# Another order of VectorE, ScalarE and SyncE work round the five-product loop of a diffusion block

## The chip, the cores and the metric

One Trainium2 chip (trn2); the kernel runs on one core. The metric is the device time of one execution in microseconds, the median of some runs. A profiled execution gives every instruction's start and duration on TensorE (PE), its weight loads (PEld), VectorE (DVE), ScalarE (ACT), GpSimd (POOL), and the DMA issues of SyncE's queue (SPq).

## The reference, cut to what matters

One layer of a diffusion backbone on 1024 latent tokens and 256 context tokens, width 1024, fp32: a mixer (long convolutions, neighbourhood attention, a recurrent scan), its output projection, and then the feed-forward part. The change lies in and before the latter:

```python
x = x + gt_m * rmsnorm(y, g_mix_post[l])
h = rmsnorm(x, g_ffn_pre[l]) * (1.0 + sc_f) + sh_f
x = x + gt_f * rmsnorm(swiglu(h, ffn_w_gu[l], ffn_w_down[l]), g_ffn_post[l])

def swiglu(h, w_gu, w_down):
    g, u = jnp.split(h @ w_gu, 2, axis=-1)
    return (jax.nn.silu(g) * u) @ w_down
```

The hidden width is 2816, 22 tiles of 128 (FT = 22); the tokens are two halves of 512; the width is 8 tiles of 128 (KT = 8).

## The kernel before, in words

Each fp32 matrix is split in two parts that TensorE takes: a rounded head (`w_hi`, written by ScalarE, L866) and a rest (`w_lo = raw - w_hi`, GpSimd, L1352). A product is head x head, head x rest, rest x head. Weights come as 512 KB tiles through two `raw` buffers, loaded by SyncE's queue. Every engine has its own program, written out by hand, and runs it in order; they meet in semaphores. A wait on SyncE therefore holds every DMA that stands behind it.

**Norms.** At the end of the output projection ScalarE copies each product to `yo` and squares the second half's into `sq1` (L1181, L1182). VectorE adds the squares up (L2082 for the second half), a product with ones sums over features (`sum_over_features`, L2579), VectorE scales it (L1977), ScalarE takes the root (`root`, L1187), VectorE the reciprocal (L1982). Number 2 is the norm of the second half's projection, number 3 that of its new x1. `add_mixed` (L1992, L1994) makes x1 from it and from x, which TensorE turns (`x_turns`, L2589); ScalarE squares x1 (L1200), VectorE adds the squares (L2002) and writes u1 (L2103).

**Gate stage** (L2635, L2638). Job f of 22 multiplies gate weight tile f with the first half's inputs in two parts: `first_half(f, 0)`, which ScalarE copies to `st1` (`first_copy`, L1228), and `first_half(f, 1)`, to which VectorE adds that copy (`first_sum`, L2040). Both results go to DRAM (`p1_store` L749, `cg_store` L754), and `first_sum(f)` waits until store f-2 has landed. The second part of job f waits for first sum f-2. SyncE's loop has for each f: `gate_dma(f + 2)`, the stores. Between the jobs the second half's inputs are made: `input_sums` and `input_rests` on VectorE (L2048 to L2061), heads on ScalarE (L1234, L1236).

**Five-product loop** (L2671, L2674). For each of 22 tiles five products of 12 matmuls give gate and up values of both halves from sums of weights (`pair_sums`, L2072 to L2077; heads L1250; rests L1468), with the stored parts loaded back (`first_dma`, L777, L779). The gated values of the first (`act_d[0]`) and the second half (`act_d[1]`) go to DRAM (L784).

**Down stage** (L2695, L2699). Job i of 22 multiplies row tile i of the down weights with a0 of the first half: `rows_dma` (L744) loads the weights, `act0_dma` (L791) a0 into one of two buffers of `a0f`; ScalarE rounds both (`head_of` L866, `act0_head` L1270), VectorE makes the rest a0l (L2161). `act1_dma` (L800) loads a1 into one of four buffers; its head and rest (L1277, L2164) are kept for the second half's products, which follow. x1 of the first half, which was stored before the gate stage, is loaded back (L835) into memory that the loop had used. SyncE's waits are these:

```python
def rows_dma(i):
    sp.wait_ge(lo_done, J_DN + i - 1)
...
def act0_dma(i):
    if i >= 2:
        sp.wait_ge(a0_lo, A0_LO0 + i - 1)
    sp.wait_ge(a_out[0], A_OUT0 + 16 * (i + 1))
```

Here `lo_done` counts GpSimd's weight rests, and `a0_lo` VectorE's rests a0l. ScalarE rounds the weights of job i+2 when job i is done.

Of the kernel before, what the change touches and what calls it, by code (L numbers as in the profile page):

```python
# [164 lines left out]
def program(nc, A, out):  # L165
    ctx = ExitStack()
    with ctx:
# [366 lines left out]
        def _(sp):  # L534
# [271 lines left out]
            for f in range(FT):  # L806
                if f + 2 < FT:
                    gate_dma(f + 2)
                else:
                    rows_dma(f + 2 - FT)  # L810
                p1_store(f)
                if f:
                    cg_store(f - 1)
                if f == FT - 2:
                    pair_dma(0)
            pair_dma(1)
# [3 lines left out]
            for u in range(FT):  # L820
                if 1 <= u < FT - 1:
                    first_dma(u + 1)
                if u + 2 < FT:
                    pair_dma(u + 2)
                if u:
                    act_store(u - 1, 1)
                act_store(u, 0)
                if u in (2, 3):
                    act0_dma(u - 2)
            act_store(FT - 1, 1)  # L830
# [3 lines left out]
            sp.wait_ge(prod, PROD0 + NP * FT)  # L834
            sp.dma_start(x1h[0][:].rearrange("p k n -> p (k n)"), x1_d).then_inc(x1_ld, 16)  # L835
            for i in range(FT):
                if i + 2 < FT:
                    rows_dma(i + 2)
                    act0_dma(i + 2)
                    act1_dma(i + 2)  # L840
                else:
                    raw_dma(i % 2, J_DN + i + 2, src_d(i + 2 - FT))

# [16 lines left out]
        def _(act):  # L860
# [377 lines left out]
            def pair_head(u, r):  # L1238

                if u:  # L1240
                    act.wait_ge(prod, PROD0 + NP * (u - 1) + r + 1)
                elif r == 4:
                    act.wait_ge(p1_out[0], P1_OUT0 + 16 * FT // 2)
                if r == 3:
                    act.wait_ge(raw2_ld[u % 2], RAW2_LD0 + 32 * (u // 2 + 1))
                    src = raw2[:, u % 2, 1, HALF:D]
                else:
                    act.wait_ge(s_ok, S_OK0 + 4 * u + (1, 3, 2, 0, 4)[r])
                    src = (s3, s2, s1, None, s4)[r][:]
                act.activation(whi[r][:], src, ACT.Copy).then_inc(wh_ok, 1)  # L1250
# [21 lines left out]
            def act1_head(i):  # L1272

                act.wait_ge(a1_ld[i % 4], A1_LD0 + 16 * (i // 4 + 1))
                if i == 0:
# [3 lines left out]
            chain = {3: lambda: root(2), 5: lambda: x1_squares(1, range(3)), 6: lambda: x1_squares(1, range(3, 6)),  # L1279
                     7: lambda: x1_squares(1, range(6, 8)), 9: lambda: root(3), 13: lambda: input_sums(0),  # L1280
                     15: lambda: input_sums(1), 16: lambda: input_sums(2), 18: lambda: input_sums(3)}
# [5 lines left out]
            for r in range(NP):  # L1287
                pair_head(0, r)
# [11 lines left out]
            for i in range(FT):  # L1300
                if i:
# [3 lines left out]
                act1_head(i)  # L1305
# [42 lines left out]
        def _(pool):  # L1348
# [121 lines left out]
            for f in range(FT):  # L1470
                rest_of(J_PRE + f)
            for u in range(FT):
                for r in range(NP):
                    pair_rest(u, r)
# [7 lines left out]
        def _(dve):  # L1482
# [541 lines left out]
            dve.nop().then_inc(n_sum, 1)  # L2024
            rstd_of(1)
            for k in range(KT + 1):
                if k < KT:
                    ffn_input(k)
                if k:
# [48 lines left out]

            link(dve.tensor_tensor(dsh[:], mod[:, 24:28, 0], mod[:, 28:32, 0], ALU.subtract))
            for k in range(1, KT):  # L2080
                dve.wait_ge(acc_free, E_OUT + KT + k + 3)
                link(dve.tensor_tensor(nrm[:], sq1[:, 0, :] if k == 1 else nrm[:], sq1[:, k, :], ALU.add))  # L2082
            dve.nop().then_inc(n_sum, 1)
            first_sum(0)
            first_sum(1)
            variance_of(2)
            inverse_root(2)
            first_sum(2)
            for k in range(KT):
                add_mixed(1, k)  # L2090
                if k in (1, 4, 6):
                    first_sum((1, 4, 6).index(k) + 3)
# [4 lines left out]
            first_sum(6)  # L2097
            first_sum(7)
            variance_of(3)
            inverse_root(3)  # L2100
            first_sum(8)
            for k in range(KT):
                dve.scalar_tensor_tensor(u1[:, k, :], x1h[1][:, k, :], affn[:, k:k + 1], rstd[:], ALU.mult, ALU.mult).then_inc(u_ok, 1)  # L2103
                if k == 4:
                    first_sum(9)
            input_sums(0)
            first_sum(10)
            input_sums(1)
            input_rests(0)
            first_sum(11)  # L2110
            input_sums(2)
            first_sum(12)
            input_rests(1)
            first_sum(13)
            input_sums(3)
            first_sum(14)
            input_rests(2)
            first_sum(15)
            input_rests(3)
            for f in range(16, FT - 1):  # L2120
                first_sum(f)
            pair_sums(0)
            first_sum(FT - 1)
# [34 lines left out]
            for i in range(FT):  # L2158
# [4 lines left out]
                dve.wait_ge(a1_hi, A1_HI0 + i + 1)  # L2163
                dve.tensor_tensor(a_lo[:, i, :], a1f[:, i % 4, :], a_hi[:, i, :].bitcast(F32), ALU.subtract).then_inc(a1_lo, 1)  # L2164
# [10 lines left out]
            dve.wait_ge(x1_ld, X1_LD0 + 16)  # L2175
# [34 lines left out]
        def _(pe):  # L2210
# [431 lines left out]
            for f in range(FT):  # L2642
                first_half(f, 0)
                if f == 2:
                    sum_over_features(2, nrm)
                if f == 8:
                    sum_over_features(3, nrm)
                if f in (4, 5, 6):
                    x_turns(range(2 * f + 3, 2 * f + 4))
                first_half(f, 1)  # L2650
                if f in (4, 5):
                    x_turns(range(2 * f + 4, 2 * f + 5))
# [151 lines left out]
```

## Time and profile before

| what | us |
|---|---|
| median of 3 runs (1439.48 to 1440.91) | 1439.52 |
| the profiled execution | 1437.32 |
| its span, first to last instruction | 1435.5 |
| TensorE busy | 1355.0 |
| VectorE busy | 950.1 |
| GpSimd busy | 597.2 |
| ScalarE busy | 574.7 |

Busy times are sums over the span. Matmuls are pipelined, so a busy TensorE is one that is not waiting, not one at its peak. The mean granted clock of TensorE was 0.984 of 2.4 GHz.

### The profile page before, as it was taken

How to read it: one execution, taken by the hardware profiler on the slowest of the kernel's cores; microseconds unless marked ns; L12 is line 12 of the kernel's file. 1: busy time of each engine (PE TensorE's matmuls, PEld its weight loads, DVE VectorE, ACT ScalarE, POOL GpSimd, SP SyncE). 2: the span in 40 equal slices, each digit the busy share in tenths (PEclk: the TensorE clock that was granted, in tenths of full speed). 3: DMA queues.
4: the chain of work that ended last, by engine and by line, in shares of the span. 5: the costliest groups of instructions: out<-in, count | busy, mean ns of one | idle time of the engine just before them, and what ended most of it. 6: DMA issues, size and time to landing. Idle time of an engine off the chain costs nothing.

```text
span 1435.5 us, 19346 instructions
## 1 busy us (share of the span) xinstructions
PE 1355.0 (94%) x7489; PEld 1104.6 (77%) x7489; DVE 950.1 (66%) x1230; ACT 574.7 (40%) x954; POOL 597.2 (42%) x333
## 2 busy tenths in 40 slices
PE   5999999999998999999998888999999979999997
PEld 1589667899987888888776666888888868887886
DVE  6764657894955888547888437777777745567522
ACT  5662644321314777734443432323333223443221
POOL 3353122061335555384343336555454514444442
PEclk9999999999999999999999999999999999999999
DMA  9852111414113445443454474455454355542342
GB/s 336 309 172 74 49 44 30 132 30 132 54 35 101 134 134 148 133 140 124 144 172 144 141 226 140 141 168 153 141 176 145 119 190 178 203 158 70 115 131 85
DMA packets 219478, 195.73 MB, mean 136 GB/s; under 512 B 12995, under 2 KB 179281, under 8 KB 219003
## 3 DMA queue, kind: packets, MB, share of 16 engines
q1 hardware_dynamic: 217395, 187.51, 41.6%
q10 hardware_dynamic: 1992, 6.99, 1.3%
q8 instruction: 59, 0.97, 0.3%
q14 instruction: 32, 0.26, 0.1%
HBM read 160.88 MB, written 33.98 MB: 136 GB/s over the span
## 4 chain that ended last, share of the span: by engine, by line
PE 72%; DVE 15%; ACT 4%; DMA 3%; issue 2%; POOL 1%; SPq 0%; DVEq 0%; ACTq 0%
PE ps L2671 13%; PE ps L2386 12%; PE ps L2218 7%; PE ps L2674 6%; PE ps L2391 6%; PE ps L2695 5%; PE ps L2223 3%; PE ps L2699 2%; DMA raw<-in_ffn_w_gu 2%; PE ps L2549 2%; PE ps L2526 1%; PE ps L2487 1%; PE ps L2404 1%; PE ps L2635 1%; DVE t_lo L2059 1%
## 5 line engine op out<-in xcount | busy, mean ns | idle before, releaser
L1352 POOL TENSOR_TENSOR w_lo<-raw,w_hi 128x1024 fp32r<-128x1024 f32 x84 | 208.3, 2480 | 298.1 <-ACT w_hi L866 298.1
L2671 PE MATMUL ps<-t_hi,whi 128*128 128x512 f32 x440 | 172.2, 391 | 8.6 <-DVE ym L2134 7.2
L1372 POOL TENSOR_TENSOR w_lo<-raw,w_hi 128x1024 fp32r<-128x1024 f32 x21 | 88.5, 4218 | 220.3 <-ACT w_hi L1011 220.3
L866 ACT ACTIVATE w_hi<-raw 128x1024 fp32r<-128x1024 f32 x84 | 89.0, 1059 | 219.4 <-PE ps L2223 81.6
L2671 PE MATMUL ps<-t_lo,whi 128*128 128x512 f32 x440 | 171.9, 391 | 0.0
L1468 POOL TENSOR_TENSOR wlo<-wsum,whi 128x512 fp32r<-128x512 f32 x88 | 123.7, 1409 | 113.2 <-ACT whi L1250 113.2
L2386 PE MATMUL ps<-ha_hi,w_hi 128*128 128x512 f32 (+2 forms) x432 | 163.5, 379 | 3.1 <-ACT p_hy L1018 2.8
L2386 PE MATMUL ps<-ha_lo,w_hi 128*128 128x512 f32 (+2 forms) x432 | 161.2, 373 | 0.0
L2674 PE MATMUL ps<-t_hi,wlo 128*128 128x512 f32 x440 | 118.2, 391 | 0.0
L1250 ACT ACTIVATE whi<-wsum 128x512 fp32r<-128x512 f32 x88 | 55.5, 633 | 148.8 <-PE ps L2674 118.1
L2671 PEld LDWEIGHTS ps<-t_hi,whi 128*128 128x128 f32 x440 | 82.9, 188 | 27.5 <-DVE ym L2134 8.4
L2391 PE MATMUL ps<-ha_hi,w_lo 128*128 128x512 f32 (+2 forms) x432 | 98.9, 371 | 0.0
L2674 PEld LDWEIGHTS ps<-t_hi,wlo 128*128 128x128 f32 x440 | 83.1, 189 | 17.4
L2671 PEld LDWEIGHTS ps<-t_lo,whi 128*128 128x128 f32 x440 | 82.9, 188 | 17.2
L2386 PEld LDWEIGHTS ps<-ha_hi,w_hi 128*128 128x128 f32 x432 | 81.7, 189 | 17.2 <-issue 3.2
L2635 PE MATMUL ps<-hb_hi,w_hi 128*128 128x512 f32 x176 | 73.4, 417 | 19.4 <-DVE st L2040 17.9
L2386 PEld LDWEIGHTS ps<-ha_lo,w_hi 128*128 128x128 f32 x432 | 81.7, 189 | 10.2
L2391 PEld LDWEIGHTS ps<-ha_hi,w_lo 128*128 128x128 f32 x432 | 80.0, 188 | 10.1
L2161 DVE TENSOR_TENSOR a0l<-a0f,a0h 128x512 fp32r<-128x512 f32 x20 | 47.7, 2386 | 53.9 <-ACT a0h L1270 53.9
L2695 PE MATMUL ps<-a0h,w_hi 128*128 128x512 f32 x176 | 69.4, 394 | 7.5 <-DVE a0l L2161 7.5
L2635 PE MATMUL ps<-hb_lo,w_hi 128*128 128x512 f32 x176 | 71.2, 404 | 0.0
L2218 PE MATMUL ps<-a_hi,w_hi 128*128 128x512 f32 x176 | 69.3, 394 | 0.0
(348 smaller groups left out, 2977.8 us busy)
## 6 DMA issues: line engine op xcount, KB each, us to landing
raw<-in_ffn_w_gu SPq DMA_DIRECT2D x66, 512.0 KB, 5.5
raw<-in_ffn_w_down SPq DMA_DIRECT2D x38, 512.0 KB, 3.7
ada1x<-in_ada_w SPq DMA_DIRECT2D x32, 512.0 KB, 4.0
raw<-in_w_in SPq DMA_DIRECT2D x22, 512.0 KB, 4.0
act_d<-ab SPq DMA_DIRECT2D x44, 256.0 KB, 2.4
ada<-in_ada_w SPq DMA_DIRECT2D x4, 2048.0 KB, 21.8
raw<-in_w_out SPq DMA_DIRECT2D x16, 512.0 KB, 3.8
p_d<-st SPq DMA_DIRECT2D x22, 256.0 KB, 2.8
```

The costliest lines, as they stand in the source:

```text
L866: act.activation(w_hi[:, b, :], raw[:, b, :], ACT.Copy).then_inc(hi_done, 1)
L1250: act.activation(whi[r][:], src, ACT.Copy).then_inc(wh_ok, 1)
L1352: pool.tensor_tensor(w_lo[:, b, :], raw[:, b, :], w_hi[:, b, :].bitcast(F32), ALU.subtract).then_inc(lo_done, 1)
L1372: pool.tensor_tensor(w_lo[:, b, :], raw[:, b, :], w_hi[:, b, :].bitcast(F32), ALU.subtract).then_inc(llo, 1)
L1468: pool.tensor_tensor(wlo[r][:], src, whi[r][:].bitcast(F32), ALU.subtract).then_inc(wl_ok, 1)
L2218: pe.matmul(dst, w_hi[:, b, k * P:(k + 1) * P], x, start=start and i_ == 0 and n == 0, stop=False)
L2386: pe.matmul(dst, w_hi[:, b, k * P:(k + 1) * P], x[:, k, a:z], start=k == 0 and n == 0, stop=False)
L2391: ins = pe.matmul(dst, w_lo[:, b, k * P:(k + 1) * P], ha_hi[:, k, a:z], start=False, stop=k == KT - 1)
L2635: pe.matmul(dst, w_hi[:, b, k * P:(k + 1) * P], x[:, k, :], start=k == 4 * s and x is hb_hi, stop=False)
L2671: pe.matmul(dst, whi[r][:, j * P:(j + 1) * P], x[:, j, :], start=j == 0 and x is t_hi[r], stop=False)
L2674: ins = pe.matmul(dst, wlo[r][:, j * P:(j + 1) * P], t_hi[r][:, j, :], start=False, stop=j == 3)
L2695: pe.matmul(ps[:, m, :], w_hi[:, b, m * P:(m + 1) * P], x[:, b, :], start=i == 0 and x is a0h, stop=False)
```

## The change

It changes orders, not the work: (1) five of the seven adds of `sq1` go before and into the first half's input loop, into `yacc` instead of `nrm`; (2) products with ones, turns, roots and squares stand at lower job numbers on TensorE and ScalarE; (3) VectorE does its norm, input sums and rests at lower numbers of first sums, and first sum f+1 follows where f followed; (4) SyncE stores sum f-2 in round f, no longer f-1, and loads the first pairs' weights in rounds 15 and 17; (5) ScalarE and GpSimd make the first pair's heads and rests in the last gate jobs, with one more wait for `c_eva`; (6) a0 tiles 2 and 3 are loaded in the last round of the five-product loop, and in the down stage SyncE loads a0 tile i+4 behind a1 tile i+2; (7) the 2 MB reload of x1 is cut into four, in rounds 4, 6, 8 and 10; (8) the a1 heads and rests lag by one round. In the diff lines without a sign are context.

```diff
--- before.py
+++ after.py
@@ -809,11 +809,11 @@
                 p1_store(f)
-                if f:
-                    cg_store(f - 1)
-                if f == FT - 2:
-                    pair_dma(0)
-            pair_dma(1)
+                if f >= 2:
+                    cg_store(f - 2)
+                if f in (15, 17):
+                    pair_dma((f - 15) // 2)
+            cg_store(FT - 2)
             first_dma(0)
...
@@ -824,22 +824,28 @@
                     act_store(u - 1, 1)
-                act_store(u, 0)
                 if u in (2, 3):
                     act0_dma(u - 2)
+                if u == FT - 1:
+                    act0_dma(2)
+                    act0_dma(3)
+                act_store(u, 0)
             act_store(FT - 1, 1)
...
             sp.wait_ge(x1_out, X1_OUT0 + 16)
-            sp.wait_ge(prod, PROD0 + NP * FT)
-            sp.dma_start(x1h[0][:].rearrange("p k n -> p (k n)"), x1_d).then_inc(x1_ld, 16)
             for i in range(FT):
...
                     rows_dma(i + 2)
-                    act0_dma(i + 2)
                     act1_dma(i + 2)
+                    if i + 4 < FT:
+                        act0_dma(i + 4)
                 else:
                     raw_dma(i % 2, J_DN + i + 2, src_d(i + 2 - FT))
+                if i in (4, 6, 8, 10):
+                    c = (i - 4) * KT * HALF // 8
+                    sp.dma_start(x1h[0][:].rearrange("p k n -> p (k n)")[:, c:c + KT * HALF // 4],
+                                 x1_d[:, c:c + KT * HALF // 4]).then_inc(x1_ld, 16)
 
...
@@ -1241,6 +1247,7 @@
                     act.wait_ge(p1_out[0], P1_OUT0 + 16 * FT // 2)
+                    act.wait_ge(c_eva, C_EVA0 + FT - 1)
                 if r == 3:
...
@@ -1276,16 +1283,19 @@
 
-            chain = {3: lambda: root(2), 5: lambda: x1_squares(1, range(3)), 6: lambda: x1_squares(1, range(3, 6)),
-                     7: lambda: x1_squares(1, range(6, 8)), 9: lambda: root(3), 13: lambda: input_sums(0),
-                     15: lambda: input_sums(1), 16: lambda: input_sums(2), 18: lambda: input_sums(3)}
+            chain = {1: lambda: root(2), 3: lambda: x1_squares(1, range(1)), 4: lambda: x1_squares(1, range(1, 4)),
+                     5: lambda: x1_squares(1, range(4, 8)), 6: lambda: root(3), 10: lambda: input_sums(1),
+                     11: lambda: input_sums(2), 12: lambda: input_sums(3)}
             for f in range(FT):
...
                 first_copy(f)
-            for r in range(NP):
-                pair_head(0, r)
+                if f == 9:
+                    input_sums(0)
+                if f >= 19:
+                    for r in ((0, 1, 2), (3,), (4,))[f - 19]:
+                        pair_head(0, r)
             for u in range(FT):
...
@@ -1297,12 +1307,13 @@
                 gate_silu(u, 1)
-            for i in range(FT):
-                if i:
+            for i in range(FT + 1):
+                if 0 < i < FT:
                     head_of(J_DN + i + 1)
...
                         act0_head(i + 1)
-                act1_head(i)
+                if i:
+                    act1_head(i - 1)
             for n, m in enumerate(M_LAST[1::2]):
...
@@ -1469,9 +1480,13 @@
                 rest_of(J_PRE + f)
+                if f >= 20:
+                    for r in ((0, 1, 2), (3, 4))[f - 20]:
+                        pair_rest(0, r)
             for u in range(FT):
-                for r in range(NP):
-                    pair_rest(u, r)
+                if u:
+                    for r in range(NP):
+                        pair_rest(u, r)
                 if u in (1, 2):
...
@@ -2022,10 +2037,20 @@
             dve.nop().then_inc(n_sum, 1)
+            def mixed_squares(ks):
+                for k in ks:
+                    dve.wait_ge(acc_free, E_OUT + KT + k + 3)
+                    link(dve.tensor_tensor(yacc[:], sq1[:, 0, :] if k == 1 else yacc[:], sq1[:, k, :], ALU.add))
+            mixed_squares(range(1, 4))
             rstd_of(1)
...
                     ffn_input(k)
+                if k in (1, 2):
+                    mixed_squares(range(k + 3, k + 4))
                 if k:
...
@@ -2076,51 +2101,46 @@
 
+            mixed_squares(range(6, KT))
+            dve.nop().then_inc(n_sum, 1)
             link(dve.tensor_tensor(dsh[:], mod[:, 24:28, 0], mod[:, 28:32, 0], ALU.subtract))
-            for k in range(1, KT):
-                dve.wait_ge(acc_free, E_OUT + KT + k + 3)
-                link(dve.tensor_tensor(nrm[:], sq1[:, 0, :] if k == 1 else nrm[:], sq1[:, k, :], ALU.add))
-            dve.nop().then_inc(n_sum, 1)
             first_sum(0)
-            first_sum(1)
             variance_of(2)
             inverse_root(2)
-            first_sum(2)
+            first_sum(1)
             for k in range(KT):
...
                 if k in (1, 4, 6):
-                    first_sum((1, 4, 6).index(k) + 3)
+                    first_sum((1, 4, 6).index(k) + 2)
                 if k >= 4:
...
             dve.nop().then_inc(n_sum, 1)
-            first_sum(6)
-            first_sum(7)
+            first_sum(5)
             variance_of(3)
             inverse_root(3)
-            first_sum(8)
+            first_sum(6)
             for k in range(KT):
...
                 if k == 4:
-                    first_sum(9)
+                    first_sum(7)
             input_sums(0)
+            first_sum(8)
+            input_sums(1)
+            first_sum(9)
+            input_rests(0)
+            input_sums(2)
             first_sum(10)
-            input_sums(1)
-            input_rests(0)
+            input_rests(1)
+            input_sums(3)
             first_sum(11)
-            input_sums(2)
+            input_rests(2)
             first_sum(12)
-            input_rests(1)
-            first_sum(13)
-            input_sums(3)
-            first_sum(14)
-            input_rests(2)
-            first_sum(15)
             input_rests(3)
-            for f in range(16, FT - 1):
+            for f in range(13, FT):
                 first_sum(f)
-            pair_sums(0)
-            first_sum(FT - 1)
+                if f == 18:
+                    pair_sums(0)
 
...
@@ -2155,13 +2175,14 @@
                 dve.tensor_tensor(ab[1][:], th1[:], c22[:], ALU.mult).then_inc(a_ok, 1)
-            for i in range(FT):
+            for i in range(FT + 1):
                 if i and i + 1 < FT:
...
                                       ALU.subtract).then_inc(a0_lo, 1)
-                dve.wait_ge(a1_hi, A1_HI0 + i + 1)
-                dve.tensor_tensor(a_lo[:, i, :], a1f[:, i % 4, :], a_hi[:, i, :].bitcast(F32), ALU.subtract).then_inc(a1_lo, 1)
+                if i:
+                    dve.wait_ge(a1_hi, A1_HI0 + i)
+                    dve.tensor_tensor(a_lo[:, i - 1, :], a1f[:, (i - 1) % 4, :], a_hi[:, i - 1, :].bitcast(F32), ALU.subtract).then_inc(a1_lo, 1)
             for n, m in enumerate(M_LAST[0::2]):
...
@@ -2172,7 +2193,7 @@
             inverse_root(4)
-            dve.wait_ge(x1_ld, X1_LD0 + 16)
+            dve.wait_ge(x1_ld, X1_LD0 + 64)
             for k in range(KT):
...
@@ -2641,15 +2662,15 @@
                 first_half(f, 0)
-                if f == 2:
-                    sum_over_features(2, nrm)
-                if f == 8:
+                if f == 1:
+                    sum_over_features(2, yacc)
+                if f in (3, 4):
+                    x_turns(range(2 * f + 6, 2 * f + 7))
+                first_half(f, 1)
+                if f in (2, 3, 4):
+                    x_turns(range(2 * f + 7, 2 * f + 8))
+                if f == 5:
                     sum_over_features(3, nrm)
-                if f in (4, 5, 6):
-                    x_turns(range(2 * f + 3, 2 * f + 4))
-                first_half(f, 1)
-                if f in (4, 5):
-                    x_turns(range(2 * f + 4, 2 * f + 5))
 
...
```

## Rows read from the trace of the kernel before

**Rows 1.** The page: TensorE's busy time, share, instructions.

```profile
PE 1355.0 (94%) x7489; PEld 1104.6 (77%) x7489; DVE 950.1 (66%) x1230; ACT 574.7 (40%) x954; POOL 597.2 (42%) x333
```

**Rows 2.** Stretches: start:end, length, busy us (instructions), granted clock, DMA share, GB/s.

```profile
697.20:853.00 155.80, 132.09 (x552) 105.10 (x552) 102.51 (x110) 55.48 (x79) 52.04 (x21) 0.95 0.49 153
853.00:1162.20 309.20, 301.94 (x1321) 248.81 (x1322) 233.15 (x263) 96.86 (x157) 157.58 (x112) 0.99 0.48 148
1162.20:1180.70 18.50, 11.02 (x49) 8.81 (x47) 4.60 (x5) 4.87 (x8) 2.73 (x2) 0.90 0.76 278
1180.70:1291.20 110.50, 110.46 (x481) 91.43 (x482) 63.11 (x43) 41.66 (x62) 47.82 (x20) 0.99 0.54 182
```

**Rows 3.** Timeline of TensorE: start, duration, line, operation, in brackets idle time before.

```profile
728.22 0.63 PE L2589 MATMUL ps<-ident,xr 128*128 128x128 f32 x4 [2.31 <-DVE x1b L1994]
...
788.10 0.80 PE L2635 MATMUL ps<-hb_hi,w_hi 128*128 128x512 f32 x1 [6.03 <-DVE st L2040]
...
865.47 0.50 PE L2671 MATMUL ps<-t_hi,whi 128*128 128x512 f32 x1 [3.91 <-DVE ym L2134]
```

**Rows 4.** Waits in the gate stage: us in total, times, longest.

```profile
ACT w_hi L866 <- DMA raw<-in_ffn_w_gu: 31.0, 8, 4.5
...
PE ps L2635 <- DVE st L2040: 17.9, 4, 6.2
```

**Rows 5.** Timeline of SyncE's queue and ScalarE, jobs 1 to 3.

```profile
714.68 0.34 SPq L754 DMA_DIRECT2D cg_d<-st  x1
715.07 1.01 SPq L560 DMA_DIRECT2D raw<-in_ffn_w_gu  x1
...
719.88 1.06 ACT L866 ACTIVATE w_hi<-raw 128x1024 fp32r<-128x1024 f32 x1 [4.50 <-DMA raw<-in_ffn_w_gu]
```

**Rows 6.** Timeline of VectorE, second half: root, square sum, input sums, rests.

```profile
721.49 3.35 DVE L1982 RECIPROCAL rstd<-nrm 128x512 f32<-128x512 f32 x1 [5.63 <-ACT nrm L1187]
724.88 0.69 DVE L2040 TENSOR_TENSOR st<-st,ps 128x512 f32<-128x512 f32 x1
...
751.05 1.28 DVE L2040 TENSOR_TENSOR st<-st,ps 128x512 f32<-128x512 f32 x2 [0.24 <-DVE nrm L2002]
...
773.66 0.75 DVE L2050 SCALAR_TENSOR_TENSOR tsum<-u,mod,tsum 128x512 f32<-128x512 f32 x1
...
782.55 4.23 DVE L2059 TENSOR_TENSOR t_lo<-tsum,t_hi 128x512 fp32r<-128x512 f32 x4 [2.03 <-ACT t_hi L1234]
```

**Rows 7.** Stretches of low granted clock, columns as in rows 2.

```profile
865.90:869.30 3.40, 3.40 (x10) 2.61 (x9) 0.84 (x2) 0.00 (x0) 0.58 (x1) 0.55 0.02 5
784.00:790.80 6.80, 2.70 (x6) 2.15 (x7) 6.76 (x11) 1.29 (x3) 0.43 (x1) 0.52 0.24 66
828.30:835.20 6.90, 5.73 (x14) 4.48 (x15) 1.86 (x4) 0.74 (x2) 0.00 (x0) 0.53 0.69 213
```

**Rows 8.** Timeline of SyncE's queue and ScalarE at the turn.

```profile
1165.87 0.38 SPq L835 DMA_DIRECT2D x1a<-x_d  x1
...
1176.57 1.06 ACT L866 ACTIVATE w_hi<-raw 128x1024 fp32r<-128x1024 f32 x1 [7.98 <-DMA raw<-in_ffn_w_down]
```

**Rows 9.** Timeline of ScalarE, GpSimd, VectorE and SyncE's queue, one down job.

```profile
1187.89 1.06 ACT L866 ACTIVATE w_hi<-raw 128x1024 fp32r<-128x1024 f32 x1 [6.61 <-PE ps L2699]
1188.86 0.61 ACT L1270 ACTIVATE a0h<-a0f 128x512 fp32r<-128x512 f32 x1
...
1189.03 2.40 POOL L1352 TENSOR_TENSOR w_lo<-raw,w_hi 128x1024 fp32r<-128x1024 f32 x1 [6.21 <-ACT w_hi L866]
...
1189.50 2.48 DVE L2161 TENSOR_TENSOR a0l<-a0f,a0h 128x512 fp32r<-128x512 f32 x1 [4.92 <-ACT a0h L1270]
...
1191.46 0.33 SPq L744 DMA_DIRECT2D raw<-in_ffn_w_down  x1
1192.01 0.32 SPq L791 DMA_DIRECT2D a0f<-act_d  x1
```

**Rows 10.** SyncE's loads of row tiles, by their line: time to landing.

```profile
DMA to landing us min/median/max: 3.4/3.7/11.4
```

## The prediction

> **What bounds the kernel now.** I read first the engines' busy time on the page, then a table of stretches. TensorE is busy for nearly the whole span [rows 1], so a gain must come from its idle or slow time. The stretches [rows 2] are the gate stage (22 jobs of 24 matmuls), the five-product loop, the turn into the down stage, and that stage's other 20 jobs. TensorE is idle for 155.80 - 132.09 = 23.7 us in the gate stage, 7.3 in the loop, 7.5 at the turn and nothing in the 110.5 us after it. The single waits are in the timeline [rows 3]: three of 6.0, 4.6 and 6.2 us in the gate stage, the first of which stands there, for the first sums of VectorE (L2040). The waits [rows 4] total 17.9 us for them and show the ring behind: ScalarE waits 31.0 us for weights. In one turn of that ring [rows 5] SyncE's store of sum 0 goes out at 714.68, only then the weight load at 715.07, and ScalarE rounds at 719.88; the square root queued behind that rounding lets VectorE idle 5.63 us [rows 6]. Each of the three is also followed by a stretch at a granted clock near 0.5, the level of 1.2 GHz [rows 7]: TensorE is busy for 2.70, about 2.7 and 5.73 us in them and loses half of that, 5.6 us.
>
> **Gate stage.** Without idle and slow time it takes 155.8 - 23.7 - 5.6 = 126.5 us. The new order asks SyncE for a sum one job older before each weight load, so the ring opens. It brings waits of its own. I went through VectorE's new list with its own durations:
> - Five of seven adds of squares go ahead of the loop. They partly fill waits, but three stand before the first variance: all-SBUF adds beside a GpSimd rounding. The stage starts 1.0 us later (bounds 0 and 3), and 0.5 us of today's small waits for the last rounded inputs stays.
> - The second-half sum (L2579), now in job 1, needs the last two adds: 0.5 us (0 to 2.3).
> - The reciprocal of that root should end near 713 instead of 724.8. From 724.88 to 751.05, 26.2 us, VectorE never waits [rows 6]; the same eight adds of x1, squares and three sums follow now, with other overlaps: I take 25 (23 to 26), so the last square sum is ready at 738. TensorE, which asks for it in job 5 instead of job 8, is there at 698.2 + 5 x 5.44 + 2.72 and some 3.8 of small items, 732. It waits 6 us (3 to 7), and the clock falls for 1.7 (0 to 2.9). VectorE's variance then waits for the rest of job 5, since first sum 5 stands ahead of it.
> - Behind that come four rounds of input sums and rests with a first sum each. A round is four sums of 0.75, rests of 4.2 and 0.7, and 0.7 for the first sum [rows 6]: 8.6 us against 5.44 of a job. It is ahead by less than that costs, and ScalarE, which stops for the sums before its copies, delays jobs 13 and 14: 3.5 us (0 to 8).
>
> Together 126.5 + 1.0 + 0.5 + 0.5 + 6 + 1.7 + 3.5 = 139.7, against 155.8: **-16.1 us** (-26 to -6).
>
> **First pair.** Its weights, heads and rests move before the gate stage's end, so the pair loop starts with full buffers: the 3.91 us wait at 865.47 [rows 3] goes, with the 1.7 us that the slow stretch behind it costs (half of 3.4) [rows 7]: **-5.6 us** (-3.9 to -7). The extra wait of ScalarE for sum 20 is over by then, and costs nothing: that sum is due a job earlier. The loop's other 7.3 - 3.9 = 3.4 us of waits, in the next two rounds, stay, as the GpSimd rests (L1352) stay beside the pair sums.
>
> **Turn to the down stage.** Now the 2 MB reload of x1 (L835) goes out at 1165.87 ahead of row tile 2 (L744), and ScalarE gets that tile at 1176.57 [rows 8]. After it, row tile 2 goes out at the same time with only 0.75 MB around it: landed after some 4.5 us, rounded, its activation's rest ready 12.4 us after the loop's end, with TensorE there at 10.9. Job 2 then starts 12.5 instead of 18.5 us after the loop.
>
> **SyncE's new order in the down loop.** This decides. In each round SyncE issues row tile i+2, a1 tile i+2, then a0 tile i+4. The last waits for the rest a0l(i+2) (L2161), as a0f has two buffers. Everything behind it waits too: row tile i+3 is the next DMA, and its raw buffer had been free for a job's time. Today [rows 9] tile i+2 and a0f i+2 wait for rest and a0l of job i, about a job earlier. Read one round from there: ScalarE rounds the weights at 1187.89, starts a0h at 1188.86 (0.97 later), VectorE a0l at 1189.50 (0.64 later), which takes 2.48 beside GpSimd's rest (L1352). SyncE issues a0f 0.03 after its end at 1191.98. In the new order the row tile goes next, 0.41 later, lands after L, and 0.02 later the next rounding starts. So the round closes on itself, without TensorE: 0.97 + 0.64 + 2.48 + 0.03 + 0.41 + 0.02 = 4.55 us + L. L today is 3.4 at least, 3.7 in the median [rows 10]; with 256 KB just ahead I take 3.9 (3.4 to 4.4). **A round is 8.45 us (7.95 to 8.95) where TensorE needs 5.44.** Eighteen row tiles, 3 to 20, are behind such a wait: 152.1 us from a0l(2) to a0l(20). The four quarters of the x1 reload, 512 KB each, go out in four of these rounds ahead of the row tile: 1.5 us each (0 to 2), 6 in all. Job 20 starts 12.4 + 152.1 + 6 = 170.5 us after the loop, job 21 ends 10.9 later, at 181.4. Today that is 18.5 + 110.5 = 129.0 [rows 2]. **+52.4 us** (+37 to +66); the six saved at the turn are in it.
>
> What is late next: nothing in SyncE's other duties is, since the a1 loads have four buffers. The lag of one of the a1 roundings is covered, as VectorE is idle for most of a round; at the end one more a_lo stands before VectorE's copies: +0.5 (0 to 1).
>
> On L, the Trainium skill has a price: "DMA: Bandwidth & Descriptors" (Anatomy of one DMA) gives some 2.0 us fixed plus the bytes at 436 GB/s, 3.2 us for a row tile; it was fitted on GpSimd's queue, and this trace's smallest is 3.4. By it the round would be 7.75 us, the change 12.6 us less, and the time 1458.
>
> **The sum.** -16.1 - 5.6 + 52.4 + 0.5 = +31.2. The profiled execution took 1437.3 (its span is 1.8 shorter); the median is 1439.5, 2.2 above. So 1468.5 for the profiled one and **1470.7 for the median, 2.2% slower**.
>
> **Rivals.**
> - *Faster: the row tiles arrive in time.* For it: the tile issued at 1191.46 lands 3.7 later, at 1195.2, and is wanted two jobs after 1187.89, at 1198.8, so it has 3.6 us to spare today; TensorE never waits there, and the bytes are unchanged. Then all gains stand: job 2 to 21 take 20 x 5.44 after 12.5, 121.3 for 129.0, -7.7; with -21.7 and +0.5 it gives 1410.6. Against it: the wait is in the queue whatever the engines do. It decides from the point where 18 rounds cost 31.2 us less than I say: a round under 6.7 us, L under 2.2, and no row tile landed in under 3.4. Chance 0.08.
> - *The clock falls in the down loop.* TensorE would be idle 3.0 of 8.45 us in each round. For: the waits of 3.91 and 6.03 were followed by a clock near 0.5 [rows 3, 7]; against: the one of 2.31 at 728.22 was not, and 3.0 lies between. If a slow stretch is 3.4 us, a job takes 7.1 and still fits the round, which is why I charge nothing. Only if the clock stays low for most of the loop does a job take 10.9: 18 x 2.4 = +44, 1514. Chance 0.04. "TensorE: Matmul & The Clock Gate" of the Trainium skill (HAM oscillation) states that waits of a few us for DMA in every round make the clock fall in every round; by that each job starts slow, and the round hides it still.
> - *The gate stage wins nothing.* VectorE's list, not the ring, is the limit: waits for sums of 20 us come back in other places. 1487. Chance 0.06.
> - *As forecast*: 0.82.
>
> The change may also not do what it says at the turn: if row tile 2 is late in spite of the smaller reloads, the 6 us saved there are lost, 1477, inside the range.
>
> **Numbers.** Slower holds the forecast, the clock and the empty gate stage, less 0.03 for a forecast whose every bound errs low: 0.89; faster 0.09; same 0.02, where same is within 0.2%, what a measurement can tell. The range: round at 7.95 and no cost of the quarters is -15, a gate stage without its two larger waits -10; not both in full: 1452. The upper end, L at 4.4, quarters at 2, small clock losses and a gate gain of 6: 1489.
>
> **What would show it.** In the down loop SyncE's row loads come every 8 to 9 us, each right behind an a0f load that waits for a0l L2161; ScalarE's w_hi waits for row DMA in some 18 rounds; TensorE idles some 3 us before each job, 50 in all. In the gate stage one wait of 3 to 7 us for VectorE's last square sum in job 5, and the stage at about 140 us. The loop starts without the 3.9 us wait. It is wrong if the row loads keep 5.4 us.

## The result and the profile after

The changed kernel takes 1479.22 us in the median (1478.04 to 1483.6) beside 1439.67 for the kernel before on the same chip: 1.0278 times as long, 95% interval 1.0256 to 1.03. The forecast was 1470.7, inside a range of 1452 to 1489. The profiled execution took 1478.04 us, with a span of 1476.2 against 1435.5.

From the page of the changed kernel: TensorE's busy time, which answers to [rows 1], the chain that ended last by engine, and ScalarE's roundings of weights.

```profile
PE 1372.9 (93%) x7489; PEld 1113.6 (75%) x7489; DVE 954.9 (65%) x1230; ACT 574.2 (39%) x954; POOL 596.0 (40%) x333
...
PE 65%; DVE 17%; DMA 6%; ACT 4%; issue 3%; SPq 1%; POOL 0%; DVEq 0%; ACTq 0%
...
L872 ACT ACTIVATE w_hi<-raw 128x1024 fp32r<-128x1024 f32 x84 | 88.9, 1058 | 254.7 <-DMA raw<-in_ffn_w_down 131.7
```

The last of these already has the cause in it: ScalarE spends 131.7 us waiting for the down weights. The stretches of the changed kernel, cut at the same events as [rows 2]: the gate stage, the five-product loop, the turn, the rounds from job 2 to job 20, the last two jobs, and what is behind the down stage.

```profile
697.30:837.30 140.00, 130.85 (x552) 105.28 (x553) 103.46 (x107) 58.99 (x84) 58.82 (x26) 0.95 0.57 174
837.30:1140.40 303.10, 299.83 (x1321) 247.67 (x1320) 229.88 (x261) 93.06 (x151) 149.72 (x107) 1.00 0.49 151
1140.40:1153.20 12.80, 11.16 (x50) 8.94 (x49) 4.05 (x4) 2.73 (x4) 2.37 (x1) 1.00 0.41 138
1153.20:1314.60 161.40, 117.86 (x432) 90.59 (x433) 54.64 (x37) 38.76 (x56) 42.59 (x18) 0.88 0.40 135
1314.60:1327.20 12.60, 12.58 (x48) 10.06 (x48) 7.29 (x6) 4.90 (x9) 4.97 (x2) 0.86 0.31 92
1327.20:1476.20 149.00, 135.83 (x643) 112.67 (x642) 67.00 (x61) 39.57 (x48) 56.50 (x23) 0.96 0.31 99
```

| stretch | before | after | measured | forecast |
|---|---|---|---|---|
| gate stage | 155.8 | 140.0 | -15.8 | -16.1 |
| five-product loop | 309.2 | 303.1 | -6.1 | -5.6 |
| turn and down stage | 129.0 | 186.8 | +57.8 | +52.4 |
| rest | 144.3 | 149.0 | +4.7 | +0.5 |
| sum | | | +40.6 | +31.2 |

The down stage is told by the waits in it; the rows are engine, what waited and for what, then us in total, times and longest.

```profile
ACT w_hi L872 <- DMA raw<-in_ffn_w_down: 131.7, 20, 8.7
DVE a0l L2181 <- ACT a0h L1277: 114.7, 20, 7.8
...
PE ps L2716 <- DVE a0l L2181: 45.2, 18, 5.0
```

These three make a circle. ScalarE rounds a0 (a0h) behind the row tile's weights, VectorE's rest a0l waits for a0h, the next a0f load waits for a0l, and the next row tile stands behind that load in SyncE's queue. One turn of it, in the timeline of SyncE's queue, ScalarE and VectorE, to be held against [rows 9]:

```profile
1161.42 0.32 SPq L791 DMA_DIRECT2D a0f<-act_d  x1
1161.79 0.42 SPq L744 DMA_DIRECT2D raw<-in_ffn_w_down  x1
...
1165.73 1.06 ACT L872 ACTIVATE w_hi<-raw 128x1024 fp32r<-128x1024 f32 x1 [6.28 <-DMA raw<-in_ffn_w_down]
1166.69 0.62 ACT L1277 ACTIVATE a0h<-a0f 128x512 fp32r<-128x512 f32 x1
...
1167.34 2.47 DVE L2181 TENSOR_TENSOR a0l<-a0f,a0h 128x512 fp32r<-128x512 f32 x1 [5.35 <-ACT a0h L1277]
...
1169.84 0.32 SPq L791 DMA_DIRECT2D a0f<-act_d  x1
```

From one a0f load to the next: 0.37 to the row tile's issue, 3.94 to its rounding, 0.96 to a0h, 0.65 to a0l, 2.47 for it and 0.03 to the next a0f load, 8.42 us. No step of it waits for TensorE. In [rows 9] it is the other way round: the row tile goes out first, at 1191.46, and the a0f load behind it, at 1192.01.

### The profile page after: what moved, and what is told of

Read it like the earlier page. It is cut to its first block, busy times and chain, and to the rows that moved or that the text cites. A ratio compares the mean times of both kernels' runs of the same rounds, so it can differ in the third digit from the quotient of the medians.

```text
span 1476.2 us, 19347 instructions
## 1 busy us (share of the span) xinstructions
PE 1372.9 (93%) x7489; PEld 1113.6 (75%) x7489; DVE 954.9 (65%) x1230; ACT 574.2 (39%) x954; POOL 596.0 (40%) x333
## 4 chain that ended last, share of the span: by engine, by line
PE 65%; DVE 17%; DMA 6%; ACT 4%; issue 3%; SPq 1%; POOL 0%; DVEq 0%; ACTq 0%
PE ps L2692 13%; PE ps L2407 11%; PE ps L2695 6%; PE ps L2239 6%; DMA raw<-in_ffn_w_down 6%; PE ps L2412 6%; DVE a0l L2181 3%; PE ps L2244 3%; PE ps L2656 2%; PE ps L2570 2%; PE ps L2547 2%; PE ps L2508 2%; PE ps L2425 1%; PE ps L2659 1%; DVE nrm L2017 1%
## 5 line engine op out<-in xcount | busy, mean ns | idle before, releaser
L872 ACT ACTIVATE w_hi<-raw 128x1024 fp32r<-128x1024 f32 x84 | 88.9, 1058 | 254.7 <-DMA raw<-in_ffn_w_down 131.7
L2716 PE MATMUL ps<-a0h,w_hi 128*128 128x512 f32 x176 | 80.5, 458 | 45.2 <-DVE a0l L2181 45.2
L2716 PEld LDWEIGHTS ps<-a0h,w_hi 128*128 128x128 f32 x176 | 39.3, 224 | 61.4 <-issue 52.7
L2716 PE MATMUL ps<-a0l,w_hi 128*128 128x512 f32 x176 | 78.2, 444 | 0.0
## 6 DMA issues: line engine op xcount, KB each, us to landing
ada<-in_ada_w SPq DMA_DIRECT2D x4, 2048.0 KB, 21.7
```

Source lines behind the costliest of these rows:

```text
L872: act.activation(w_hi[:, b, :], raw[:, b, :], ACT.Copy).then_inc(hi_done, 1)
L2716: pe.matmul(ps[:, m, :], w_hi[:, b, m * P:(m + 1) * P], x[:, b, :], start=i == 0 and x is a0h, stop=False)
```

## The experiments

They are compared by the time of each and by four stretches of the profiled execution, cut where TensorE starts or stops waiting (us). Gate: from the wait ahead of the first product of the gate stage to its last. Loop: the five-product loop with the wait ahead of it. Down: from its first product to the wait ahead of the tail's product with ones. End: from there. What lies ahead of the gate stage is the same code in all of them, and took 694.1 to 697.4 us; a difference of that size between two profiled spans says nothing. The gate stage of the kernel before and of the one with the a0 order alone is the same code too, and took 155.4 and 159.2: between kernels with the old gate stage, a difference under 4 us in one profile each says nothing either.

| kernel | median | ratio, 95% | gate | loop | down | end |
|---|---|---|---|---|---|---|
| before | 1439.67 | | 155.4 | 310.6 | 145.7 | 127.6 |
| changed | 1479.22 | 1.0278 (1.0256-1.03) | 142.6 | 303.1 | 204.0 | 131.8 |
| a0 loads as before | 1415.76 | 0.9828 (0.9812-0.9845) | 142.7 | 303.1 | 138.5 | 132.4 |
| a0 order alone | 1496.04 | 1.0385 (1.0368-1.0403) | 159.2 | 309.3 | 200.6 | 127.6 |
| row tile first | 1418.6 | 0.9849 (0.9829-0.9869) | 142.9 | 303.1 | 144.4 | 132.9 |
| gate and loop only | 1417.94 | 0.9841 (0.9824-0.9859) | 142.9 | 303.1 | 145.3 | 127.7 |
| a0 rounded first | 1413.88 | 0.9811 (0.9781-0.9841) | 142.6 | 303.1 | 136.9 | 133.0 |
| quarters late | 1468.3 | 1.0197 (1.0163-1.0231) | 142.5 | 303.1 | 192.4 | 132.6 |
| lag undone | 1411.14 | 0.9789 (0.9759-0.982) | 142.5 | 303.1 | 140.7 | 127.7 |
| sum in job 6 | 1409.3 | 0.9785 (0.9753-0.9817) | 136.1 | 303.1 | 138.7 | 131.8 |
| the last two together | 1406.08 | 0.9757 (0.9737-0.9776) | 137.3 | 303.1 | 140.2 | 127.6 |
| ... quarters late too | 1404.77 | 0.9749 (0.973-0.9768) | 138.1 | 303.1 | 138.8 | 127.7 |
| ... a0 rounded first | 1402.95 | 0.9736 (0.9718-0.9755) | 138.1 | 303.1 | 136.6 | 127.6 |
| store order alone | 1432.74 | 0.9957 (0.994-0.9975) | 153.6 | 310.3 | 147.3 | 127.7 |

The ratios are to the kernel before on the same chip, 1439.6 to 1441.4 us in the median.

**The a0 loads as before.** The changed kernel with SyncE's loads of a0 tiles where they were:

```diff
-                if u == FT - 1:
-                    act0_dma(2)
-                    act0_dma(3)
...
                     rows_dma(i + 2)
+                    act0_dma(i + 2)
                     act1_dma(i + 2)
-                    if i + 4 < FT:
-                        act0_dma(i + 4)
```

> The changed kernel with SyncE's a0 loads as they were: a0 tile i+2 behind row tile i+2 in the down stage, none in the last round of the five-product loop. Theory (row tile i+3 queues behind an a0 load that waits for a0l of job i+2, so a round is 4.55 us plus the landing): the rounds go back to 5.44 us, the down stage from 186.8 to about 121, and the time to 1409 to 1414. Rival (the down stage is long for another reason: the quarters of the reload, the lag of the a1 roundings, or the clock): 1465 to 1479.

1415.76 us, 1.8 above the expected range. The down stretch falls from 204.0 to 138.5, and of the rounds' waits only the one of 1.3 us at the turn is left. The new order of the a0 loads costs 63.5 us and turns a kernel 1.7% faster into one 2.8% slower.

**The a0 order alone.** The same lines, with `act_store(u, 0)` behind them as in the changed kernel, now as the only change to the kernel before.

> The kernel before with only the new order of the a0 loads (tile i+4 behind a1 tile i+2, tiles 2 and 3 in the last round of the five-product loop); the 2 MB reload of x1 stays whole. Theory: row tile 2 is as late as before, then 18 rounds of 8.4 us with row loads each right behind an a0 load: +52 to +56, 1491 to 1496, up to 5 more if the tail grows with it. Rival (the ring needs the quarters or the lag): within 5 us of 1440.

1496.04, as expected: +54.9 in the down stretch, although nothing else was changed. With the first, the order of these loads is both enough for the loss and needed for it.

**Each a0 tile behind the next row tile.**

```diff
                     rows_dma(i + 2)
+                    if 4 <= i + 3 < FT:
+                        act0_dma(i + 3)
                     act1_dma(i + 2)
-                    if i + 4 < FT:
-                        act0_dma(i + 4)
```

> The changed kernel with the a0 tiles still loaded early (2 and 3 in the last round of the loop), but each later one right behind the row tile of one job less: row tile i+2, a0 tile i+3, a1 tile i+2. Theory (place in the queue decides): the row tile's wait is over some 0.6 us before a0l of the job before it, the rounds are TensorE's 5.44 us, 1409 to 1414, as without the early a0 loads. Rival (loading a0 into its two buffers early is itself what couples the rounds): 1460 or more.

1418.6: the circle is open (144.4), but 4.6 us over the range. TensorE waits 0.8 to 1.7 us in four rounds, each right behind one in which a quarter of x1 stands ahead of the row tile. There is little to spare in this order; that the quarters cause it is read from the timeline and was not tried by itself.

**The gate stage and the loop only.** The changed kernel with its whole down stage as before: a0 loads, 2 MB reload in one piece, no lag.

> The changed kernel with the whole down stage as before: a0 loads, the single 2 MB reload of x1, and the a1 roundings without lag. Theory: only the gains of the gate stage (15.8 us) and of the first pair (6.0) are left, 1417 to 1419, and the 7.5 us wait of TensorE at the turn is back. Rival (part of that gain belongs to the down stage's start, or is given back there): 1425 or more.

1417.94, as expected. Gate and loop are the changed kernel's (142.9, 303.1), down and end the kernel before's (145.3, 127.7): the parts add up, and the two gains are independent of what happens in the down stage. The wait at the turn is back, 7.1 us.

**ScalarE rounds a0 before the weights.** SyncE's order stays as changed. Only ScalarE's loop is edited:

```diff
                 if 0 < i < FT:
-                    head_of(J_DN + i + 1)
                     if i + 1 < FT:
                         act0_head(i + 1)
+                    head_of(J_DN + i + 1)
```

> The changed kernel with one edit on ScalarE: in the down loop it rounds tile i+1 of the activation's first half before the weights of the row tile, not after. SyncE's order stays as changed: row tile, a1 tile, then the a0f load that waits for the rest a0l(i+2). Theory (a ring closed on itself: row tile, weight rounding, a0h, a0l, a0f load, next row tile): the rounding before the row tile's takes the row tile out of what the a0f load waits for, so the ring opens with the same DMAs in the same order; 18 rounds lose their waits, the down stage falls from 186.8 to about 124 us and the median to 1414 (1410 to 1419), beside the 1415.8 of the run that moved the DMA instead. Rival (SyncE's order itself, more DMAs close together or too late, costs the time): it stays within 10 us of 1479.

1413.88. This is the experiment that shows the mechanism: the same DMAs in the same order, and 65 us less. It also answers the rival that SyncE's order by itself costs the time. The a0f load still waits for a0l, but a0l no longer waits for the row tile. One stretch of its timeline:

```profile
1175.97 0.32 SPq L791 DMA_DIRECT2D a0f<-act_d  x1
1176.34 0.42 SPq L744 DMA_DIRECT2D raw<-in_ffn_w_down  x1
...
1180.80 0.68 DVE L2181 TENSOR_TENSOR a0l<-a0f,a0h 128x512 fp32r<-128x512 f32 x1
...
1181.50 0.32 SPq L791 DMA_DIRECT2D a0f<-act_d  x1
```

The loads come 5.53 us apart, near a job's 5.44, and the window over the turn and the down jobs has TensorE busy all through:

```profile
1142.00:1267.00 125.00, 124.99 (x552) 103.18 (x551) 73.34 (x51) 50.65 (x71) 52.86 (x22) 1.00 0.59 199
```

**The quarters of x1 late.**

```diff
-                if i in (4, 6, 8, 10):
-                    c = (i - 4) * KT * HALF // 8
+                if i in (18, 19, 20, 21):
+                    c = (i - 18) * KT * HALF // 4
```

> The changed kernel with the four 512 KB quarters of the x1 reload in iterations 18 to 21 of SyncE's down loop, where no row tile of the down stage stands behind them any more, in place of iterations 4, 6, 8 and 10. Theory: each quarter lengthened the round it stood in, from 8.3 to 10.1-10.8 us by the timeline, so 7 to 9 us go and the median is 1471 (1469 to 1473); the tail doesn't wait for the reload, as it has over 20 us for it. Rival (the long rounds come from the falls of the clock, and the quarters are hidden): no change, 1478 to 1480.

1468.3, 10.9 less, just below the expected range: the quarters cost more than the 7 to 9 us I had read for them. The first and the last of 19 job starts, in TensorE's timeline of this kernel:

```profile
1154.76 0.47 PE L2716 MATMUL ps<-a0h,w_hi 128*128 128x512 f32 x1 [1.74 <-DVE a0l L2181]
...
1306.17 0.47 PE L2716 MATMUL ps<-a0h,w_hi 128*128 128x512 f32 x1 [0.81 <-DVE a0l L2181]
```

18 rounds without a quarter take 151.41 us, 8.41 each. In the changed kernel they go from 1153.12 to 1314.62:

```profile
1153.12 0.47 PE L2716 MATMUL ps<-a0h,w_hi 128*128 128x512 f32 x1 [1.64 <-DVE a0l L2181]
...
1314.62 0.47 PE L2716 MATMUL ps<-a0h,w_hi 128*128 128x512 f32 x1 [2.67 <-DVE a0l L2181]
```

That is 161.50, so the four quarters cost 10.1 us, 2.5 each.

**The lag undone.** The kernel with a0 loads as before and, besides, the second half's roundings in the round in which they were:

```diff
-            for i in range(FT + 1):
-                if 0 < i < FT:
+            for i in range(FT):
+                if i:
                     head_of(J_DN + i + 1)
...
-                if i:
-                    act1_head(i - 1)
+                act1_head(i)
```

with the same on VectorE.

> The changed kernel with SyncE's a0 loads as before (the run of 1415.8) and, besides, the roundings of the activation's second half without their lag of one job, on ScalarE and VectorE. Theory: the lag leaves two all-SBUF subtractions for VectorE at the end of the down stage, so its copies and sums of squares start later and TensorE waits 4.4 us for them ahead of the tail, with a fall of the clock, where the kernel before waits 1.9: that goes, and the median is 1411.5 (1410 to 1413.5). Rival (the wait comes from how VectorE's and GpSimd's adds happen to lie, not from the lag): 1415 to 1417.

1411.14. The end stretch is 127.7 instead of 132.4, and in all kernels of the table the lag goes with 131.8 to 133.0 and no lag with 127.6 or 127.7. But TensorE's wait for a0l at the turn grows from 1.3 to 2.27 us and has a fall of the clock behind it, so the down stretch gives 2.2 back. The median is 4.6 below that of the other kernel; the two were timed on different occasions and their intervals just overlap, so the size of the net gain is not sure, while the 4.7 us in the end stretch are plain.

**The last sum of squares in job 6.** Again on the kernel with a0 loads as before:

```diff
-                if f == 5:
+                if f == 6:
                     sum_over_features(3, nrm)
```

> The changed kernel with SyncE's a0 loads as before (the run of 1415.8) and, besides, TensorE's ones product over the last squares (root 3) in job 6 in place of job 5 of the gate stage. Theory: the 5.1 us wait and the slow clock behind it (3.4 us of the clock's fall, 1.7 us lost) turn into a job's work, but VectorE's list behind the root begins later by up to the same time, and later jobs wait for it; part comes back: 1412.5 (1411 to 1414.5). Rivals: VectorE has spare time behind it, all 6.8 us gained, 1409; or it has none, 1415 to 1417.

1409.3, below the expected 1411 to 1414.5 and at the 1409 of the rival with all gained. The gate stretch falls by 6.6 us, most of the wait of 5.0 and of the 2.5 that TensorE loses in the slow stretch behind it (busy 5.0 us at a granted clock of 0.50, not the 3.4 I had taken). VectorE's list behind it has most of that time to spare.

**Versions to beat both kernels.** The last two together:

> A version meant to beat both kernels: the changed kernel with SyncE's a0 loads as before, the activation's second half rounded without its lag, and the last ones product over squares in job 6 in place of job 5. Alone, the second of these gave -4.6 us by medians and the third -6.5 beside the run with the first. Theory (they lie at different stages and add up): 1405 (1403 to 1407). Rival (they overlap: a late VectorE at the one takes from the other): 1408 to 1410.

1406.08: they add up. With the quarters late besides:

> The version meant to beat both kernels with, besides, the four quarters of the x1 reload in the last four iterations of SyncE's down loop in place of iterations 4, 6, 8 and 10. Theory: where no ring is closed the quarters are hidden, so what cost 11 us in the changed kernel costs nothing here: the same within 1 us. Rival (they hold up row tiles in any order): 3 to 10 us faster.

1404.77, the same within the intervals. What costs 10.9 us in the closed circle is hidden in this open one. And with ScalarE rounding a0 first, SyncE's order as changed:

> The changed kernel with ScalarE rounding the activation's first half ahead of the row tile's weights, SyncE's order as changed, the second half rounded without lag and the last ones product in job 6. Theory (the ring is open either way, and how it was opened makes no difference): the same as the version with SyncE's a0 loads as before, within 1.5 us, about 1404. Rival: the earlier a0 tiles take the 2.4 us wait for a0l at the turn away, and it is 2 to 4 us faster than that version.

1402.95, the fastest, 2.6% below the kernel before. The rival holds by the trace: in the first of the three TensorE waits 3.39 us for a0l at the turn, here not at all, and the down stretch is 136.6 for 140.2. By the medians it is 3.1, with intervals that overlap.

**The store order alone.** The kernel before with one edit in SyncE's gate loop:

```diff
-                if f:
-                    cg_store(f - 1)
+                if f >= 2:
+                    cg_store(f - 2)
...
+            cg_store(FT - 2)
```

> The kernel before with one part of the change alone: SyncE stores each first sum one job later in the gate stage, so a weight load no longer stands behind the store of the newest sum. VectorE's, ScalarE's and TensorE's orders stay as before. Theory: the ring of store, weight load and rounding was only a part of the gate stage's idle time; the waits for weights behind late sums go (4 to 10 us of the 16), the rest came from VectorE's and ScalarE's new order: 1433 (1430 to 1436) beside 1439.5 before. Rival 1 (the ring was all of it): 1423 to 1425. Rival 2 (the order of the adds was all of it, and the later store only makes first sums wait for their buffer): 1439 to 1442.

1432.74, in the range. By the times of whole runs this is 3.6 to 8.6 us faster than the kernel before on the same chip (1440.34). The stretches can't place that gain: the gate stretch is 1.8 us shorter than in the kernel before, less than the 3.8 by which this stretch differs between two kernels with the same code in it. So the 4 to 10 us that I expected are neither shown nor refuted as a gain of the gate stage. Its waits in the gate stage, to be held against [rows 4]:

```profile
ACT w_hi L867 <- PE ps L2639: 55.5, 21, 4.8
...
ACT st L1229 <- DVE st L2041: 18.8, 5, 4.1
...
PE ps L2636 <- DVE st L2041: 16.2, 4, 4.6
DVE st L2041 <- DMA cg_d<-st: 11.0, 2, 5.6
```

ScalarE's 31.0 us for weights are gone, so the ring is open; yet TensorE waits 16.2 us for first sums where it waited 17.9. So most of these waits don't come from the late weights; that they come from the order of VectorE's list is the reading that is left, and was not tried alone.

## Why the prediction was right, and where it was off

**The mechanism** was right and is shown. A circle through the row tile, its rounding, a0h, a0l and the a0f load was forecast at 4.55 us + 3.9 and measures 8.41 where nothing else stands in it. Taking the DMA out of it and taking the rounding out of it both open it. The rival in which the row tiles arrive in time gave 1410.6; with the circle open at either place the change takes 1413.9 or 1415.8.

**The rounds.** 18 x 8.45 = 152.1 forecast, 151.4 measured without quarters. The Trainium skill's price for a landing ("DMA: Bandwidth & Descriptors", Anatomy of one DMA) would have made the round 7.75 us, an estimate: the trace doesn't agree. The row tiles land after 3.5 us at least, 4.0 in the median and 6.2 at most in the changed kernel:

```profile
DMA to landing us min/median/max: 3.5/4.0/6.2
```

**The quarters** are a mis-sized term: 6 forecast with 2 each as the bound, 10.1 measured. Each lengthens its round by 2.5 us in the mean, where I had taken 1.5.

**The clock.** That its falls are hidden by the round was right. The changed kernel's rounds have a mean granted clock of 0.88, with ten slow stretches of 3.4 or 6.8 us in the down stage; with the quarters late there are eight, and its rounds take 8.41 us each against the 8.45 forecast without any charge for the clock. Two of the ten stretches of the changed kernel:

```profile
1178.40:1181.80 3.40, 3.40 (x10) 2.58 (x10) 0.20 (x1) 0.00 (x0) 0.00 (x0) 0.52 0.78 260
...
1253.50:1260.40 6.90, 4.94 (x12) 3.91 (x13) 2.41 (x2) 1.14 (x2) 1.27 (x2) 0.51 0.42 152
```

Not hidden is the last, in jobs 20 and 21: 12.6 us for 10.9, a term of 1.7 that the sum lacks. The clock fell in about half of the rounds. By the rule of the Trainium skill that I cited ("TensorE: Matmul & The Clock Gate", HAM oscillation) it would fall in every round, so the trace doesn't agree.

The 5.4 us by which the down stage exceeds its +52.4 are quarters 4.1, the last clock fall 1.7, the turn 0.3, and the rounds less 0.7.

**The turn.** Job 2 starts 12.8 us after the loop, forecast 12.5.

**The tail** is where a step failed: "The lag of one of the a1 roundings is covered", with 0.5 us for one a_lo more. It measures 4.7. Two a_lo stand back to back, the copies start 0.8 later against the end of the down stage, and four instead of three of the sum's all-SBUF adds last 2.8 us and not 0.69. In VectorE's timeline of the changed kernel and TensorE's product behind it:

```profile
1323.61 3.09 DVE L2185 TENSOR_TENSOR a_lo<-a1f,a_hi 128x512 fp32r<-128x512 f32 x2 [5.16 <-ACT a_hi L1284]
...
1345.70 2.84 DVE L1987 TENSOR_TENSOR nrm<-nrm,a_f 128x512 f32<-128x512 f32 x1
...
1348.65 1.56 PE L2600 MATMUL ps<-nrm,ones 128*128 128x512 f32 x2 [4.23 <-DVEq L2193]
```

The kernel before waits 1.72 us at this product:

```profile
1309.60 1.13 PE L2579 MATMUL ps<-nrm,ones 128*128 128x512 f32 x2 [1.72 <-DVEq L2172]
```

The other 2.5 us of wait and 1.7 for the 3.4 us of slow clock behind it, which the kernel before doesn't have there, make up nearly all of the 4.7. The kernel with the lag undone has the 1.72 us wait again and no such fall. VectorE is idle for most of a round, as I said, but what counted was the last one.

**The gate stage.** -15.8 for -16.1, in part by luck. The stretch starts with the first product and leaves out TensorE's wait ahead of it, which grew from 1.0 to 2.5 us as the forecast's first term says (1.0 us later); it didn't show because the code ahead took 1.4 us less in this execution. With the waits, by the cuts of the experiments' table, gate and loop together give -20.3 for the forecast -21.7. Inside the stretch TensorE is idle 9.2 us where the other terms had 10.5, but the clock falls three times and not once:

```profile
697.30:700.70 3.40, 3.40 (x8) 2.72 (x9) 3.40 (x6) 1.99 (x3) 0.00 (x0) 0.50 0.36 104
738.20:745.00 6.80, 4.91 (x10) 3.20 (x11) 4.57 (x4) 0.63 (x1) 1.24 (x1) 0.50 0.31 89
789.40:792.80 3.40, 3.40 (x10) 2.65 (x9) 3.40 (x4) 1.65 (x3) 2.16 (x1) 0.50 0.65 191
```

Half of the busy 11.7 us is 5.9, an estimate, for a term of 1.7. Together with the 126.5 us of work that is 1.6 us more than the 140.0 measured, a difference that I haven't traced. The root's reciprocal ends at 713.60 (forecast near 713), and the wait of job 5 stands where it was put, VectorE's last square sum near 740 (738), the wait 5.0 us (6); one for a late first sum behind the input sums is there too:

```profile
740.09 1.22 PE L2600 MATMUL ps<-nrm,ones 128*128 128x512 f32 x1 [4.96 <-DVEq L2118]
...
788.51 0.50 PE L2656 MATMUL ps<-hb_hi,w_hi 128*128 128x512 f32 x1 [2.77 <-DVE st L2065]
```

The reason I gave was right only in part. "So the ring opens" named the later stores as what frees the stage; alone they gain 3.6 to 8.6 us by the times of whole runs, where the changed gate stage and loop together gain 23.0 (the run with the gate and loop only). VectorE's and ScalarE's new lists are what is left as the cause of most of the rest. That is an inference; neither was tried alone. One cost I hadn't seen: first sums wait 28.0 us for their buffer to be stored, which in the gate stage costs TensorE little.

```profile
DVE st L2065 <- DMA cg_d<-st: 28.0, 8, 7.5
```

**The first pair.** -6.1 for -5.6: the wait of 3.91 and its clock fall are gone, and two waits of 1.6 us in the next two rounds stay.

## What to carry to other kernels

In a queue that issues in order, the wait of one load is a wait of all loads behind it: before a load is put ahead, follow what its buffer waits for, and if that chain comes back to a load behind it, the round has the length of the chain, however idle the engines are. Such a chain was cut here at two of its steps, and one swapped pair of lines on ScalarE does as well as undoing the DMAs. And in the closed chain an unrelated transfer of 512 KB in the queue costs 2.5 us; in the open one, with the a0 loads as before, the times show no cost. A profile of one execution can't price a few microseconds: the same gate stage took 155.4 and 159.2 us in two kernels.

## What was not expected of the hardware

- Waits of nearly the same length were followed by a slow clock or not. In the kernel with the lag undone a wait of 2.27 us was; in the first version that beats both, one of 3.39 us at the same place was not, nor was the one of 1.64 at 1153.12 above.
- Row tiles, all of 512 KB, landed after 3.5 to 6.2 us, and a slow one needs no quarter ahead of it: the one issued at 1178.39 was rounded at 1183.81, the one before, issued at 1170.21, at 1173.95. That makes single rounds of 9.9 us among those of 8.2.
- The same code ahead of the gate stage took 694.1 to 697.4 us from one profiled execution to another, and the old gate stage 155.4 and 159.2.
